# A hybrid encoder layer on eight cores: gate, attention divisor, own keys and the order of the query units rearranged

## The chip, the cores and the metric

The kernel runs on all 8 cores of one Trainium2 chip. There is one launch, and every core runs the same program on its own data; the cores exchange nothing. The metric is the device time of the slowest core in microseconds (us), a median of runs. Engines: PE is TensorE, DVE is VectorE, ACT is ScalarE, POOL is GpSimd, SP is SyncE, which here only issues DMAs.

## The reference, cut to what matters

One layer of an encoder trunk for 512 prompt frames and 32 sample frames, width 1024, all in float32:

```python
x = x + 0.5 * SwiGLU_1(rmsnorm(x))                  # 1024 -> 2816 -> 1024
h = rmsnorm(x)
gq, gk, gv, gr, glr, sq, sk, sv, gA, gB = split(h @ w_in)
la = log_sigmoid(glr @ w_gate_up + b_gate) / 16      # glr has 16 columns, la 4 heads x 128
# gated linear attention (GLA), 4 heads, keys 128, values 256:
#   S_t = diag(exp(la_t)) S_{t-1} + k_t^T v_t ;  o_t = q_t S_t
# sliding-window attention (SWA), 16 query heads, 2 key heads of 64, window 128, sinks:
#   p = exp(s - m) / (sum(exp(s - m)) + exp(sink - m)) ;  o = p @ v
m = sigmoid(gA) * (o_gla @ w_branch_gla) + sigmoid(gB) * (o_swa @ w_branch_swa)
x = x + m @ w_out
x = x + 0.5 * SwiGLU_2(rmsnorm(x));  y = rmsnorm(x)
```

Outputs are y, the GLA states of the prompt and of the sample, and the newest 128 key and value rows of both.

## The kernel before, in words

**Work of a core.** Core c owns 64 prompt frames (OWN). It computes the first feed-forward layer, the GLA keys and values and the gate for T = 512 columns, its own 64 frames last and all frames ahead of them before (zero where there are none), and takes the state ahead of its frames from them (step PS). On core 0 the sample's 32 frames stand at columns S0 to W0. Everything behind (queries, attention, merge, second feed-forward layer) runs on NO = 96 rows: 64 own and 32 of the sample. The state of the own frames is `state_o`, that of the sample `state_s`; all cores carry both.

**Precision.** A float32 product is made of three with rounded parts: high x high, high x low, low x high. For each unit of weights (128 x 1024, 512 KB) SP loads `raw`, ACT writes the high part `wH` (`split`, L905), and POOL or DVE the low part `wL` = raw - wH (L591, L1068). Units 1 and 3 of each block of queries, gates and outputs are "native": one product with the float32 weights straight from `raw`.

**Order.** `program_order` lists steps (L118 on): F1I (44 units), F1O (24), then `mixing_order` (L84), then F2I, F2O. Each engine walks the same list, each with its own code for a step, so a step's place in the list is its place in every engine's queue. Units are loaded by SP in order; a slot of `raw` comes free when its unit's low part is written, or, for a native unit, when PE has used it. From a few late units on, slots are added in memory that a named step frees (`FREED_BY`: the last AV, the last LV, the last PS, the last OX). ACT splits three units ahead. The low parts are POOL's for units 2 up to `U_LATE`; `low_on_pool` (L267) indexes the list of names with u - U_MIX, which is negative for u = 0 and 1: there it comes out as POOL for unit 0 and DVE for unit 1.

**Start.** PE runs eight float32 products on a zero tile `fs` as a warm-up, which DVE clears once the vectors have landed (L1116). Then `first_blocks` does the first two units as inputs arrive: high x high and, two column blocks behind, high x low of the inputs; all low x high of the weights come last. DVE writes the low inputs `hL` (L1122).

**Into the mixing part.** GLR computes the gate's 16 columns with a whole unit of 128 (24 products). Behind it on PE stands the norm's product, which waits for DVE's sum of squares (L1081). DVE then scales the own rows (hO), evicts GLR (L1238, one operation), the window keys SK with four copies into `kst_o` and `kst_s`, and the window values SV (L1241, L1242). At step VK ACT waits for SV's eviction, issues six output DMAs and only then splits the next unit. LG multiplies the gate with `gup` in float32, two records of PE each.

**Gated keys and queries.** After a GK block DVE writes `gk` (L1256) and copies 64 + 32 own columns of it to `kg` (`gather`, L1112, L1113). SQ is two blocks of four units; DVE evicts each to `junk` (also `qtok`) behind step LA in its queue, and PE's step QT (L663) turns it.

**Attention.** Six steps of SC (scores), EX (exponentials on ACT, with the sum of each row by accum_out), PR (turn the probabilities), AV (values, 64 columns a key head; DVE: sum plus sink, reciprocal L1347 on 128 x 2, scaling to `otok` L1348), OT (turn `otok`, copy to `osum`). After the last OT DVE makes `osHL`.

**GLA.** GP, GE, GX make decays; LV per head adds six levels into A; OX per head has five float32 products of 256 columns: A x values, own and sample queries x own and sample state, own and sample keys x values (the last two update the states). GN writes both states out from ACT's queue, 512 KB each.

## Time and profile before

| what | us |
|---|---|
| runs shown: median (lowest, highest) | 733.98 (733.65, 734.39) |
| the profiled execution's own time | 731.63 |
| its span on the slowest core | 729.8 |
| spans of the eight cores | 724.5 to 729.8 |
| PE busy, DVE busy, ACT busy, POOL busy | 705.6, 410.8, 246.6, 240.6 |

The profile is one execution, read on core 0, times from the first instruction. A row of the timeline gives start, duration, engine, line, operation, what is written from what, count, and in brackets the idle time before it and what ended that. Matmul ends are modelled, so the distance of two starts says what one costs. F1I and F1O run from about 28 to 387 us, the mixing part to about 615, the second feed-forward layer after that.

### The profile page before, as it was taken

Reading aid. Unit: us, or ns where it says so; the run is one execution under the profiler, and the core shown is the slowest. Engines: PE = TensorE matmul, PEld = TensorE weight load, DVE = VectorE, ACT = ScalarE, POOL = GpSimd, SP = SyncE. Lnnn points to the kernel's source line nnn. Section 1 sums busy time; section 2 is a strip of 40 time slices with the busy share of each in tenths; the row PEclk is TensorE's granted clock in tenths of the full one; section 3 lists DMA queues with packets and bytes.
Section 4 is the critical chain, followed back from the end, with each engine's and each line's share of the span. In section 5 each row is a group of like instructions: output and inputs, shape, how many; then the busy total and the mean of one; then the engine's idle time right before and its main releaser. Section 6 shows DMA issues by size and latency. Waiting matters only on the chain.

```text
span 729.8 us, 7959 instructions; the slowest of 8 cores (724.5 to 729.8 us)
## 1 busy us (share of the span) xinstructions
PE 705.6 (97%) x2993; PEld 514.7 (71%) x2993; DVE 410.8 (56%) x621; ACT 246.6 (34%) x312; POOL 240.6 (33%) x103
## 2 busy tenths in 40 slices
PE   7899999999999999999999998999999999999995
PEld 4688888888888888888888655777766645566663
DVE  4596645546546441121116476787952587798795
ACT  5442222222222213121222234343221334755574
POOL 1356444444544444434443443444332000000000
PEclk9999999999999999999999999999999999999999
DMA  8423332223223223332333345553767399999992
GB/s 273 138 86 116 98 104 88 90 92 108 86 88 112 80 80 104 85 104 79 109 97 120 131 144 161 157 144 87 231 184 222 93 313 326 343 318 341 319 339 97
DMA packets 33078, 114.69 MB, mean 157 GB/s; under 512 B 4352, under 2 KB 4960, under 8 KB 33040
## 3 DMA queue, kind: packets, MB, share of 16 engines
q1 hardware_dynamic: 30752, 110.00, 48.1%
q10 hardware_dynamic: 2288, 4.18, 2.0%
q8 instruction: 24, 0.39, 0.2%
q14 instruction: 14, 0.11, 0.1%
HBM read 112.56 MB, written 1.70 MB: 157 GB/s over the span
## 4 chain that ended last, share of the span: by engine, by line
PE 73%; DMA 13%; DVE 9%; ACT 2%; issue 2%; ACTq 0%; POOL 0%; SPq 0%; DVEq 0%
PE bank L597 71%; DMA raw<-f 10%; DMA raw<-mix 2%; DVE hL L1122 1%; DVE wL L1068 1%; DMA raw<-f1i 1%; DVE A L1407 1%; ACT wH L905 1%; DVE kg L1112 0%; PE bank L825 0%; PE bank L663 0%; DVE osHL L1059 0%; DVE gb L1295 0%; DVE kst_s L1059 0%; POOL wL L591 0%
## 5 line engine op out<-in xcount | busy, mean ns | idle before, releaser
L591 POOL TENSOR_TENSOR wL<-raw,wH 128x1024 fp32r<-128x1024 f32 (+1 forms) x99 | 240.4, 2432 | 313.6 <-ACT wH L905 313.5
L905 ACT ACTIVATE wH<-raw 128x1024 fp32r<-128x1024 f32 (+1 forms) x168 | 174.5, 1045 | 241.0 <-PE bank L597 127.3
L597 PE MATMUL bank<-hH,wH 128*128 128x512 f32 (+1 forms) x472 | 186.3, 398 | 0.3 <-POOL wL L591 0.3
L597 PE MATMUL bank<-hL,wH 128*128 128x512 f32 (+1 forms) x472 | 183.4, 391 | 2.7 <-DVE hL L1122 2.7
L597 PE MATMUL bank<-hH,wL 128*128 128x512 f32 (+1 forms) x472 | 182.0, 391 | 0.0
L597 PEld LDWEIGHTS bank<-hL,wH 128*128 128x128 f32 x472 | 88.4, 188 | 25.0 <-DVE hL L1122 3.5
L597 PEld LDWEIGHTS bank<-hH,wH 128*128 128x128 f32 x472 | 88.6, 188 | 23.3 <-issue 2.5
L597 PEld LDWEIGHTS bank<-hH,wL 128*128 128x128 f32 x472 | 88.5, 188 | 21.0
L1068 DVE TENSOR_TENSOR wL<-raw,wH 128x1024 fp32r<-128x1024 f32 x69 | 82.6, 1223 | 16.5 <-ACT wH L905 15.4
L597 PE MATMUL bank<-wH,hO 128*96 128x512 f32 x204 | 70.6, 427 | 1.1 <-DVE wL L1068 0.5
L597 PE MATMUL bank<-hidH,wH 128*128 128x512 f32 x176 | 69.5, 395 | 0.0
L597 PE MATMUL bank<-hidL,wH 128*128 128x512 f32 x176 | 69.5, 395 | 0.0
L597 PE MATMUL bank<-hidH,wL 128*128 128x512 f32 x176 | 69.5, 395 | 0.0
L1195 DVE TENSOR_TENSOR fp<-bank,rstd 128x512 f32<-128x512 f32 x22 | 15.2, 693 | 90.8 <-PE bank L597 90.7
L1205 DVE SCALAR_TENSOR_TENSOR xT<-bank,xT 128x512 f32<-128x512 f32 x8 | 5.5, 692 | 100.8 <-PE bank L597 100.8
L1199 DVE TENSOR_TENSOR fp<-fs,fp 128x512 f32<-128x512 f32 x22 | 52.4, 2381 | 0.7
L943 ACT ACTIVATE ft<-fg 128x512 f32<-128x512 f32 x22 | 13.9, 632 | 111.2 <-DVE fg L1192 111.1
L597 PEld LDWEIGHTS bank<-wH,hO 128*96 128x96 f32 x204 | 31.9, 162 | 21.7 <-issue 9.2
L597 PE MATMUL bank<-wL,hO 128*96 128x512 f32 x102 | 40.1, 393 | 0.0
L597 PEld LDWEIGHTS bank<-hidH,wH 128*128 128x128 f32 x176 | 33.0, 187 | 8.2
L597 PEld LDWEIGHTS bank<-hidL,wH 128*128 128x128 f32 x176 | 33.0, 187 | 8.0
L597 PEld LDWEIGHTS bank<-hidH,wL 128*128 128x128 f32 x176 | 33.0, 187 | 8.0
(241 smaller groups left out, 691.3 us busy)
## 6 DMA issues: line engine op xcount, KB each, us to landing
raw<-mix SPq DMA_DIRECT2D x75, 512.0 KB, 6.1
raw<-f SPq DMA_DIRECT2D x66, 512.0 KB, 17.7
raw<-f1i SPq DMA_DIRECT2D x44, 512.0 KB, 3.4
raw<-f1o SPq DMA_DIRECT2D x16, 448.0 KB, 3.3
raw<-f1o SPq DMA_DIRECT2D x8, 512.0 KB, 3.5
xT<-x ACTq DMA_DIRECT2D x2, 512.0 KB, 7.3
xT<-x SPq DMA_DIRECT2D x2, 512.0 KB, 11.7
tab<-table ACTq DMA_DIRECT2D x1, 626.5 KB, 7.5
```

The lines of the kernel that those rows point to most:

```text
L591: pool.tensor_tensor(low[:, 0:n], raw[RAW_SLOT[u][0]][:, 0:n], high[:, 0:n].bitcast(F32), ALU.subtract).then_inc(s_low_pool, 1)
L597: return pe.matmul(out, lhsT, rhs, start=start, stop=stop, skip_group_check=True)
L905: act.activation(wH[s][:, 0:n], raw[RAW_SLOT[u][0]][:, 0:n], ACT.Copy).then_inc(s_wH, 1)
L943: act.activation(ft[:, :], fg[:, :], ACT.Tanh, scale=0.5).then_inc(s_tanh, 1)
L1068: dve.tensor_tensor(part[:, 0:n], raw[RAW_SLOT[u][0]][:, 0:n], high[:, 0:n].bitcast(F32), ALU.subtract).then_inc(s_low_dve, 1)
L1122: dve.scalar_tensor_tensor(out=hL[:, k], in0=xT[:, k], scalar=vec[:, G_FFN1 + k:G_FFN1 + k + 1], in1=hH[:, k].bitcast(F32), op0=ALU.mult, ...
L1195: empty(dve.tensor_tensor(fp[:, :], out[:, :], rstd[:, :], ALU.mult), b)
L1199: link(dve.tensor_tensor(fp[:, :], fs[:, :], fp[:, :], ALU.mult))
L1205: empty(dve.scalar_tensor_tensor(out=xT[:, name], in0=out[:, :], scalar=0.25, in1=xT[:, name], op0=ALU.mult, op1=ALU.add), b)
L1407: m = dve.tensor_tensor(late, late, alev[0:NO, i, 0:n // 2].rearrange("p (a f) -> p a f", f=f), ALU.add)
```

## The change

The warm-up tile is cleared before the vectors are waited for, with seven products instead of eight; unit 0's low part goes to DVE; the first blocks take low weights as they go and the low inputs three blocks behind. The gate's unit holds 16 columns six times (48 high and 48 low by turns) and the `gate_up` rows six times, in 640 columns; GLR is 16 products with 96 columns of weights, its eviction three DVE operations, and LG one rounded product over 96 rows. Own keys `kg` are written from PSUM. The last unit of a query block stands ahead of LA. Attention values stand beside ones (`vkeys`), the sink's exponential is one more key, AV gives output and divisor with queries in the columns, DVE takes reciprocals of 64 x 128 and writes `osum`; OT goes. One state and one set of keys and queries per core, masked by tables, replaces own and sample.

```diff
-    u("GK1", ("LA", 0), ("LG", 1), "SQ0.3", ("DE", 0), ("SP", 1), "SQ1.0", "SQ1.1", ("QT", 0), ("KD", 0))
-    u("GK2", ("LA", 1), ("LG", 2), "SQ1.2", ("DE", 1), ("SP", 2), ("PT", 0), "SQ1.3", "GQ0.0", ("QT", 1), ("KD", 1))
+    u("GK1", "SQ0.3", ("LA", 0), ("LG", 1), ("DE", 0), ("SP", 1), "SQ1.0", ("QT", 0), "SQ1.1", ("KD", 0))
+    u("GK2", "SQ1.2", "SQ1.3", ("LA", 1), ("LG", 2), ("DE", 1), ("SP", 2), ("PT", 0), "GQ0.0", ("QT", 1), ("KD", 1))
...
-FIRST, WARM = 5, 8
+FIRST, WARM = 5, 7
...
-    return 2 <= u < U_LATE or (u < U_F2I and "." not in MIX_UNITS[u - U_MIX])
+    return 2 <= u < U_LATE or (U_LATE <= u < U_F2I and "." not in MIX_UNITS[u - U_MIX])
...
+                if u == U_MIX:
+                    gate = gate_columns(parts(u)[0], u)
+                    pool.wait_ge(s_wH, SPLIT_RANK[u])
+                    pool.tensor_tensor(gate[:, :, :, 1], gate_raw(u), gate[:, :, :, 0].bitcast(F32), ALU.subtract
+                                       ).then_inc(s_gate_low, 1)
+                    pool.wait_ge(s_gate_low, 1)
+                    pool.tensor_tensor(gup[:, :], gate_up_raw(u), gup[:, :].bitcast(F32), ALU.subtract
+                                       ).then_inc(s_low_pool, 1)
...
-                    if k >= 2:
-                        lows_of_x(k - 2)
+                    if k >= 1:
+                        low_of_w(0, k - 1)
+                    if k >= 2:
+                        low_of_w(1, k - 2)
+                    if k >= 3:
+                        low_of_x(k - 3)
+                low_of_w(0, KD - 1)
                 for k in (KD - 2, KD - 1):
-                    lows_of_x(k)
-
-                for u in range(2):
-                    pe.wait_ge(*parted(u))
-                    for k in range(KD):
-                        m = mm(banks[u][:, :], parts(u)[1][:, k * P:(k + 1) * P], hH[:, k], start=False,
-                               stop=(k == KD - 1))
-                    m.then_inc(s_unit, 1)
+                    low_of_w(1, k)
+                for k in range(KD - 3, KD):
+                    low_of_x(k)
...
+                elif kind == "GLR":
+                    out = bank_free(b)
+                    u, rows = units[0], 3 * 2 * GRANK
+                    pe.wait_ge(*parted(u))
+                    for k in range(KD):
+                        pe.wait_ge(s_h, KD + k + 1)
+                        gate = parts(u)[0][:, k * rows:(k + 1) * rows]
+                        mm(out[0:rows, :], gate, hH[:, k], start=(k == 0), stop=False)
+                        m = mm(out[0:rows, :], gate, hL[:, k], start=False, stop=(k == KD - 1))
+                    m.then_inc(s_unit, 1)
+                    norm(1)
...
-                    pe.wait_ge(s_mixin, 16 * 4)
-                    mm(bank_free(b)[:, :], gup[:, name * P:(name + 1) * P], glr[0:GRANK, :]).then_inc(s_att, 1)
+                    mm(bank_free(b)[:, :], gup[:, name * P:(name + 1) * P], glr[:, :]).then_inc(s_att, 1)
...
-                            m = mm(out[:, g * SHD:(g + 1) * SHD], pts[0:n, name % 2, g, i, :],
-                                   v[i][0:n, g * SHD:(g + 1) * SHD], start=(i == 0), stop=(i == 1))
+                            m = mm(out[:, g * P:(g + 1) * P], vkeys[0:n, v + i, g], pts[0:n, name % 2, g, i, :],
+                                   start=(i == 0), stop=(i == 1))
...
-                elif kind == "OT":
-                    pe.wait_ge(*emptied("AV", name))
-                    pe.transpose(bank_free(b)[:, 0:P], otok[:, :], ident).then_inc(s_att, 1)
...
-                    mm(out[0:NO, 0:GDV], qebo[:, name], state_o[:, name], start=False, stop=False)
-                    mm(out[0:NO, 0:GDV], qebs[:, name], state_s[:, name], start=False)
+                    mm(out[0:NO, 0:GDV], qeq[:, name], state[:, name], start=False)
                     out = bank_free(b + 1)
-                    mm(out[:, 0:GDV], kdTo[0:NO, name], v)
-                    mm(out[:, GDV:2 * GDV], kdTs[0:NO, name], v).then_inc(s_att, 1)
+                    mm(out[:, 0:GDV], kdTo[0:NO, name], v).then_inc(s_att, 1)
...
-                    act.wait_ge(s_unit, U_MIX)
-                    act.dma_start(gup[:, :], gate_up).then_inc(s_mixin, 16)
-                    act.dma_start(cvc[:, :], cache_v).then_inc(s_mixin, 16)
-                    act.dma_start(state_s[:, :, :], state_in).then_inc(s_state, 16)
+                    act.wait_ge(s_ones, 1)
+                    for g in range(SKV):
+                        act.dma_start(vkeys[:, 2, g, values(g)], cache_v[:, values(g)]).then_inc(s_vs, 16)
+                    act.dma_start(state[:, :, :], state_in).then_inc(s_state, 16)
...
-                       ACT.Exp, scale=SHD ** -0.5, bias=nmax[:, c:c + 1], accum_out=den[:, c:c + 1])
+                       ACT.Exp, scale=SHD ** -0.5, bias=nmax[:, c:c + 1])
...
-                    act.dma_start(o_state_p, state_o[:, :, :]).then_inc(s_out, 16)
-                    act.dma_start(o_state_s, state_s[:, :, :]).then_inc(s_out, 16)
+                    act.dma_start(o_state, state[:, :, :]).then_inc(s_out, 16)
...
+            dve.memset(fs[:, :], 0.0).then_inc(s_warm, 1)
+            dve.memset(gup[:, :].bitcast(F32), 0.0).then_inc(s_gate_zero, 1)
             dve.wait_ge(s_vec, 16)
-            dve.memset(fs[:, :], 0.0).then_inc(s_warm, 1)
...
+                        dve.memset(vkeys[:, :, :, :], 1.0).then_inc(s_ones, 1)
+                        dve.wait_ge(s_ones, 1)
+                        for i, c in ((1, OWN), (3, NS)):
+                            for g in range(SKV):
+                                dve.memset(vkeys[c:c + 32, i, g, values(g)], 0.0)
...
-                    empty(dve.tensor_tensor(glr[0:GRANK, :], out[0:GRANK, :], rstd[0:GRANK, :], ALU.mult), b)
+                    n = 3 * 2 * GRANK
+                    rows = slice(2 * GRANK, 2 * 2 * GRANK)
+                    link(dve.tensor_tensor(la2[1][0:n, :], out[0:n, :], rstd[0:n, :], ALU.mult))
+                    link(copy(glr[:, :], la2[1][0:n, :]))
+                    empty(dve.tensor_tensor(glr[rows, :], la2[1][rows, :], glr[rows, :].bitcast(F32), ALU.subtract), b)
...
-                    empty(dve.tensor_tensor(gk[:, name % 2], out[:, :], rstd[:, :], ALU.mult), b)
-                    gather(kg[:, name], gk[:, name % 2])
+                    dve.tensor_tensor(gk[:, name % 2], out[:, :], rstd[:, :], ALU.mult)
+                    dve.tensor_tensor(kg[:, name, 0:OWN], out[:, PRE:T], rstd[:, PRE:T], ALU.mult)
+                    empty(dve.tensor_tensor(kg[:, name, OWN:NO], out[:, S0:W0], rstd[:, S0:W0], ALU.mult), b)
...
-                    link(dve.tensor_tensor(rden, den[:, c], esum[:, c], ALU.add))
-                    link(dve.reciprocal(rden, rden))
-                    empty(dve.tensor_tensor(otok[:, :].rearrange("p (g d) -> p g d", g=SKV),
-                                            out[:, 0:P].rearrange("p (g d) -> p g d", g=SKV),
-                                            rden.unsqueeze(2).broadcast_to([P, SKV, SHD]), ALU.mult), b)
-                elif kind == "OT":
...
+                    for g in range(SKV):
+                        sums = out[values(1 - g), g * P:(g + 1) * P]
+                        m = dve.reciprocal(rden[values(g), g * P:(g + 1) * P], sums)
+                    link(m)
+                    for g in range(SKV):
+                        m = dve.tensor_tensor(dst[values(g)],
+                                              out[values(g), g * P:(g + 1) * P].rearrange("p (j t) -> p j t", t=t),
+                                              rden[values(g), g * P:(g + 1) * P].rearrange("p (j t) -> p j t", t=t),
+                                              ALU.mult)
+                    empty(m, b)
                     if name == NSTEP - 1:
                         all_parts(osHL, s_os)
```

Beside these: VK's eviction writes six parts instead of three, PS adds to the masked state instead of copying, KT has one scaled copy instead of two, OX one state update instead of two, and in GX one masked product replaces two.

## Rows read from the trace of the kernel before

**Rows 1.** The chain that ended last, in order of time: start, duration, what.
```profile
34.50 358.40 PE bank L597 x1536
```

**Rows 2.** One stretch of the attention: length, busy PE, PEld, DVE, ACT, POOL, granted clock, DMA share, GB/s.
```profile
459.40:526.40 67.00, 65.91 (x327) 48.19 (x325) 56.24 (x146) 22.41 (x42) 29.66 (x12) 1.00 0.54 156
```

**Rows 3.** The DMA queue's waits from 555 us on: us in total, times, longest.
```profile
SPq L568 <- DVE state_o L1321: 16.2, 1, 16.2
```

**Rows 4.** A stretch of the feed-forward tail, columns as in rows 2.
```profile
600.00:640.00 40.00, 38.05 (x145) 20.95 (x144) 28.36 (x42) 22.11 (x27) 0.00 (x0) 1.00 1.00 334
```

**Rows 5.** Timeline of the first 28 us: PE, POOL, ACT, DVE.
```profile
4.93 8.71 PE L597 MATMUL norm_bank<-fs 128*128 128x512 f32 x16 [4.93 <-DVE fs L1116]
...
10.57 2.36 POOL L591 TENSOR_TENSOR wL<-raw,wH 128x1024 fp32r<-128x1024 f32 x1 [10.12 <-ACT wH L905]
...
11.01 1.04 ACT L905 ACTIVATE wH<-raw 128x1024 fp32r<-128x1024 f32 x1
...
11.14 2.35 DVE L1122 SCALAR_TENSOR_TENSOR hL<-xT,vec,hH 128x512 fp32r<-128x512 f32 x1 [6.26 <-ACT hH L926]
...
13.41 1.21 DVE L1068 TENSOR_TENSOR wL<-raw,wH 128x1024 fp32r<-128x1024 f32 x1
...
14.54 8.97 DVE L1122 SCALAR_TENSOR_TENSOR hL<-xT,vec,hH 128x512 fp32r<-128x512 f32 x7
...
27.88 0.40 PE L597 MATMUL bank<-hH,wH 128*128 128x512 f32 x1
```

**Rows 6.** Timeline from the last F1O eviction to GK1: DVE, POOL, ACT, PE.
```profile
388.65 0.75 DVE L1075 SCALAR_TENSOR_TENSOR hL<-xT,vec,hH 128x512 fp32r<-128x512 f32 x1
389.32 3.50 DVE L1081 TENSOR_TENSOR sqsum<-sqsum,sqs 128x512 f32<-128x512 f32 x2
...
399.15 4.78 POOL L591 TENSOR_TENSOR wL<-raw,wH 128x1024 fp32r<-128x1024 f32 x2 [6.89 <-ACT wH L905]
...
399.62 0.68 DVE L1238 TENSOR_TENSOR fs<-bank,rstd 16x512 f32<-16x512 f32 x1
...
400.83 0.84 DVE L1059 TENSOR_SCALAR kst_o<-kT 64x192 f32<-64x192 f32 x1
401.60 2.38 DVE L1059 TENSOR_SCALAR kst_s<-kT 64x32 f32<-64x32 f32 x1
...
408.51 1.06 ACT L905 ACTIVATE wH<-raw 128x1024 fp32r<-128x1024 f32 x1 [8.49 <-DVE vkeys L1254]
...
412.18 0.47 PE L597 MATMUL bank<-hH,wH 128*128 128x512 f32 x1 [0.33 <-POOL wL L591]
```

**Rows 7.** DVE groups of the attention by line: names, shapes, count | busy us, mean ns | idle before.
```profile
L1346 DVE TENSOR_TENSOR small<-small 128x2 f32<-128x2 f32 x6 | 2.8, 464 | 2.9 <-PE bank L597 2.7
...
L1347 DVE RECIPROCAL small<-small 128x2 f32<-128x2 f32 x6 | 1.0, 166 | 0.2
...
L1348 DVE TENSOR_TENSOR otok<-bank,small 128x128 f32<-128x128 f32 x6 | 1.7, 291 | 0.2
...
L1297 DVE TENSOR_SCALAR small<-gb 128x1 f32<-128x1 f32 x4 | 0.6, 154 | 0.1
```

**Rows 8.** Timeline of the gated keys and queries: PE, POOL, DVE.
```profile
417.93 1.12 PE L597 MATMUL bank<-fs,gup 16*128 16x512 f32 x2
...
418.84 2.22 DVE L1112 COPY kg<-gk 128x64 f32<-128x64 f32 x1
...
424.81 0.56 PE L663 MATMUL bank<-tab,junk 96*128 96x96 f32 x4 [0.77 <-DVE junk L1059]
...
430.45 4.70 POOL L591 TENSOR_TENSOR wL<-raw,wH 128x1024 fp32r<-128x1024 f32 x2 [0.90 <-ACT wH L905]
...
439.76 0.55 PE L663 MATMUL bank<-tab,junk 96*128 96x96 f32 x4 [2.62 <-DVE junk L1059]
```

**Rows 9.** Timeline of PE in OX0 and at LV2.
```profile
523.85 0.59 PE L597 MATMUL bank<-state_s,qebs 128*96 128x256 f32 x2
...
526.41 1.22 PE L597 MATMUL bank<-lev 128*96 128x32 f32 x12 [1.10 <-DVE vtmp L1262]
```

173 lines of the change are left out of this document (103 added, 70 removed).

## The prediction, made before the changed kernel was run

> **What bounds the kernel now.** I read the chain of waits first, then the timeline where PE stands idle, then the DMA queue's waits. In the chain one row of 1536 PE products fills 358.40 us [rows 1]: 358.40/1536 = .2333 us each, without a gap. So the feed-forward layer in front goes at PE's pace, and only what makes PE start earlier helps there. In the mixing part PE is busy 65.91 of 67.00 us of the stretch read [rows 2]; what it loses are single waits for DVE or POOL, which the timeline gives in brackets. Further on the bound changes. SP stands once, for 16.2 us, on the last eviction of step PS (L1321) [rows 3], because the slots that the next weights go into are freed by it; afterwards the DMA share is 1.00 at 334 GB/s, with PE waiting for weights [rows 4]. So the tail starts when the last PS is evicted. A microsecond that PE gains before it moves the whole tail; one gained after it is worth nothing; bytes that leave the tail are worth their transfer.
>
> All terms are against the profiled execution, 731.63 (span 729.8 and 1.8 around it). It stands 2.35 below the median of 733.98, and I carry this distance over unchanged.
>
> **1. Start: -4.3** (-3.8 to -4.5). The warm-up waits 4.93 for a clear that itself waits for the vectors, and its 16 records take 8.71 [rows 5]. Cleared first, with 14 records (8.71 x 14/16 = 7.6), it ends near 9. Then the first two units need unit 1's high part, at 11.01 + 1.04 = 12.05. From there 48 products x .2333 = 11.2 end at 23.3, if nothing is late. The last low input comes at 14.54 + 8.97 = 23.51 now. Unit 0's low part moves to DVE, ahead of the other inputs (+1.2, an estimate by half of POOL's 2.36); in exchange the first low input, 2.35 beside POOL's 2.36, falls to the .75 of an undisturbed one [rows 5, 6], -1.6. That is 23.1, two products behind it 23.6. Before, the next unit's first product stood at 27.88 [rows 5]: -4.3. Everything up to the mixing part follows at PE's pace.
>
> **2. The thin gate: 0** (0 to -1.9). It has 16 products instead of 24 (8 x .2333 = 1.87), but behind it on PE stands the norm's product, and that waits for DVE's sum of squares, 389.32 + 3.50 = 392.82 [rows 6], which is itself held by POOL's work on a feed-forward unit that the change leaves. So PE waits where it multiplied.
>
> **3. Entry to the mixing part: +2.1** (-.3 to +2.6). The gate's eviction, one operation of .68 at 399.62, becomes three in a chain. The second and third read only SBUF. An operation of that kind beside POOL's low parts (4.78 for two, from 399.15) shows what happens: the copy of 64 x 32 took 2.38, and that of 64 x 192 .84 [rows 6]; with .15 and .35 as estimated prices undisturbed (.154 is one column [rows 7]) 2.7 of this is waiting. So the second operation ends with POOL's first (about 401.5) and lets POOL's second in, and the third runs behind that, to about 405.1 instead of 400.3: +4.8. The collisions of the window keys' copies, 2.7, are then behind POOL and go. What waits in DVE's queue behind the eviction is SK, SV, and on them VK, ACT's split at 408.51, POOL's low part and GK1 at 412.18, where PE already waits for it (.33) [rows 6]. +4.8 - 2.7 = +2.1. The lower end is no such chain at all, with the .33 gone; the upper adds .5 for the operations' order. VK's six small parts and the clearing of `vkeys` run while DVE waits for POOL: 0, or some 1 us if it does not.
>
> **4. Queries ahead of LA: -3.4.** QT waits .77 and 2.62 for `junk` [rows 8]; its eviction now stands ahead of LA's operations. What is late next are the low weights of GK3: POOL ends its pair at 430.45 + 4.70 = 435.15, GK3 begins behind QT, at 440.1. Take off 3.4, and .7 for LG twice, and it begins at 435.3: it just holds. The bounds are 0 and -3.4.
>
> **5. LG: three x -.72 = -2.2.** One LG costs 1.12 for two records [rows 8], of which some .17 overlap the next (a product's row is .40 long at .2333 distance [rows 1, 5]): .95, against .2333 for one rounded product. LG0 lies in the wait of part 3.
>
> **6. Own keys from PSUM: 0.** The copy that took 2.22 beside POOL [rows 8] now reads PSUM, some .2. On PE nothing waits for `kg` until GX; what waited on DVE behind it is already in part 4.
>
> **7. Attention: 0** (0 to +2.5). PE: the records of AV stay eight; OT goes, little. DVE counts. Removed per step: .464 (sum of divisor), .166 (reciprocal), .291 (scaling) and OT's copy, as large [rows 7]: 1.21, x 6 = 7.3, and one of KT's two copies, .7. Added: 12 reciprocals of 64 x 128 and 12 products of .29. The trace has a reciprocal of two columns only: .166 [rows 7]. If all of this grows with columns, 128 cost 10.6; if none does, .29 like a plain operation. An operation on one column takes .154 [rows 7], so the second and the division make .012, about 6.5 ns a column: .153 + 128 x .0065 = 1.0, which I take, as the nearer row. Then 12 x 1.0 + 3.5 - 8.0 = +7.5 of DVE, in a stage where it has 67.00 - 56.24 = 10.76 free [rows 2]: hidden on average. The cover ends at 1.27 a reciprocal.
>
 By that the cover would be used up to .6 us, and the sum nearer 724; the row above speaks for slightly less, and cannot separate the two.
>
> **8. LV2: +.3** (-1.1 to +1.0). PE waits 1.10 for DVE [rows 9]. OX0's shorter PE work (two of its pairs) is swallowed there. The ends are the wait gone, and a whole reciprocal (1.0) more of DVE ahead of it; in between I take little, since the last step of the attention stands some blocks ahead.
>
> **9. OX1 and OX2: -1.7.** One state and one update less: a pair of records of 256 columns is .59 long [rows 9], .42 without overlap; two pairs, two heads, 4 x .42. OX3 stands behind the last PS.
>
> Up to the last PS: -4.3 + 2.1 - 3.4 - 2.2 + .3 - 1.7 = **-9.2**.
>
> **10. Bytes in the tail: -1.6.** One state of 524,288 bytes instead of two is written there: .524 MB at 334 GB/s [rows 4] = 1.57.
>
> At nothing: the thinner unit of the gate (192 KB less, behind the feed-forward weights); ACT's and POOL's splits of it, where both wait; the exponentials without sums on ACT; PS's operation with the old state (.48 for .43); ACT's six DMA issues at VK and six at the front, as many as before. Without that cover each is under half a microsecond.
>
> Sum: -9.2 - 1.6 = -10.8; 731.63 becomes 720.8, the median **723.2**.
>
> **Rivals.**
> (a) *The queries' wait turns into a wait for weights.* GK3's low part holds by some tenths only (part 4); freed slots, landing, split and POOL stand in line. Nothing of the 3.4 would come: 726.6. Against: the same slots are freed earlier too.
> (b) *DVE's order binds in the attention.* The free 10.76 is an average; a reciprocal of 1.2, or two standing ahead of a GV eviction that PE needs, costs up to 2.5: 725.7. For: the wait at LV2 shows DVE at its limit there.
> (c) *Collisions fall out better.* No chain of part 3 (-2.4) and no wait at LV2 (-1.1): 719.7.
> (d) *The tail does not follow.* If the DMA tail is set by something other than the last PS, only its bytes count: 732.4. Against: the 16.2 us of SP on exactly that eviction.
> (e) *Slower: the reciprocal is the price.* With 27 ns a column, inside my bounds, it takes 3.5; 12 x 3.5 + 3.5 - 8.0 - 10.76 = +26.7 on the path: 749.9. It makes the kernel slower than before from 12 r - 15.3 = 10.8, that is 2.2 us each. Against: two columns cost .012 over a plain operation.
>
> **Chances.** Forecast .55, (a) .17, (b) .12, (c) .08, (d) .05, (e) .03. The best ends of all terms but part 2 sum to -4.5 -.3 -3.4 -2.2 -1.1 -1.7 -1.6 = -14.8, 719.2, and OT's records some tenths more: 718.5. The worst without (d) and (e), with part 4 at 0, sum to -3.8 + 2.6 - 2.2 + 2.5 + 1.0 - 1.7 - 1.6 = -3.2, 730.8; that all of them meet is unlikely, so I take 718.5 to 729.0, leaving out (d), (e) and a few hundredths of the rest. A measurement of this kernel tells some .2% (1.5 us) from no change. Faster by more: all but (e) and most of (d), .93; within it .04; slower .03.
>
> **What would show it.** Unit 2's first product near 23.6; a wait of PE for DVE ahead of the norm's product, as long as the products saved; the third operation of the gate's eviction ending behind POOL's second low part; no wait for `junk` at QT, and GK3 without a wait for POOL; a reciprocal row of 64 x 128 near 1.0; the last PS about 9 earlier, the full DMA from there, and one state write. Wrong it would be first by a first product later than 25, a reciprocal above 1.3, or low weights awaited at GK2 or GK3.

## The result, and the profile after

The changed kernel is slower: 737.31 us against 734.05 (medians of 15 runs each on one chip). The ratios leave out the runs that a lower clock on some cores disturbed, five of these 15 and every one of e17 and e18 below. The median of the other ten is 736.2; the ratio is 1.0039, with a 95% interval of 1.0024 to 1.0055. The forecast was 723.2, in a range of 718.5 to 729.0. So some 13 us of gain are missing, and the sign is wrong.

The profiled execution of the changed kernel spans 729.2 us on core 0, the core whose rows stand ahead of the prediction, and 733.3 on core 4, its slowest. Cores differ by some microseconds, so I set marks side by side as means over the eight cores of each trace: the start of an operation in the core's timeline, added up over the cores and divided by eight. Single cores lie up to 4 us on either side of these means.

| mark | before | changed | difference | the forecast's sum up to here |
| --- | --- | --- | --- | --- |
| unit 2's first product | 27.45 | 25.86 | -1.6 | -4.3 |
| GK1's eviction | 417.84 | 420.28 | +2.4 | -2.2 |
| GK3's eviction | 445.16 | 443.00 | -2.2 | -7.0 |
| GV0's eviction | 458.51 | 459.55 | +1.0 | -7.8 |
| GV4's eviction | 524.14 | 527.81 | +3.7 | -7.8 |
| the last PS's eviction | 576.60 | 579.99 | +3.4 | -9.2 |
| last instruction | 727.40 | 729.41 | +2.0 | -10.8 |

Three stretches are to be explained: the start (2.7 us missing), the way to GK1 (1.9 more lost than forecast), and above all GK3 to GV4, where the forecast gains .8 and the kernel loses 5.9. The tail follows the last PS, and is 1.4 shorter.

The start, timeline of PE on core 0 of the changed kernel:

```profile
1.46 8.08 PE L626 MATMUL norm_bank<-fs 128*128 128x512 f32 x14 [1.46 <-DVE fs L1162]
11.05 0.49 PE L626 MATMUL bank<-hH,wH 128*128 128x512 f32 x1 [1.52 <-ACT hH L972]
12.12 1.84 PE L626 MATMUL bank<-hH,wH 128*128 128x512 f32 x3 [0.57 <-ACT wH L951]
...
24.79 0.39 PE L626 MATMUL bank<-hH,wH 128*128 128x512 f32 x1
```

and stretches of the same core, columns as in [rows 2], two at the start and two around LV2:

```profile
12.00:16.00 4.00, 3.88 (x10) 2.94 (x11) 4.00 (x6) 3.95 (x8) 0.00 (x0) 0.58 1.01 391
16.00:20.00 4.00, 4.00 (x19) 3.21 (x18) 2.15 (x4) 3.56 (x6) 2.38 (x1) 1.00 1.02 349
...
526.00:530.00 4.00, 1.26 (x13) 1.26 (x14) 3.69 (x13) 0.00 (x0) 0.00 (x0) 1.00 0.37 127
530.00:534.00 4.00, 4.00 (x12) 2.75 (x11) 3.79 (x8) 1.57 (x3) 2.04 (x1) 0.60 0.01 2
```

The warm-up ends at 9.54 and unit 1's high part is used at 12.12, as forecast; but PE stands idle 1.52 and .57 in between, and the granted clock of the next stretch is .58: most of it was run at the lower of the two levels, and holds 10 products where the next one holds 19. Around LV2 it is the same: idle first, then .60. In the kernel before the warm-up reached to 13.64 [rows 5]. Core 6 of the same execution is the control: it had much the same idle times (1.52 and .45), its clock stayed at 1.00, and its unit 2 begins 11.5 us behind unit 1's high part, for the forecast's 23.6 - 12.05 = 11.55; the mean of the eight cores is 13.0.

The way into the mixing part, timeline of core 0 of the changed kernel:

```profile
391.21 1.13 PE L626 MATMUL norm_bank<-sqsum,tab 128*128 128x512 f32 x2 [1.81 <-DVE sqsum L1128]
...
391.98 0.91 DVE L1202 MEMSET vkeys<- 128x1024 f32 x1 [0.16 <-issue]
392.96 0.42 DVE L1206 MEMSET vkeys<- 32x64 f32 x4
...
397.87 2.46 DVE L1221 COPY hO<-osum 128x192 f32<-128x192 f32 x1
...
401.23 1.65 DVE L1106 TENSOR_SCALAR glr<-fg 96x512 fp32r<-96x512 f32 x1
402.91 0.68 DVE L1293 TENSOR_TENSOR glr<-fg,glr 32x512 fp32r<-32x512 f32 x1
...
412.24 0.47 PE L626 MATMUL bank<-hH,wH 128*128 128x512 f32 x1 [1.59 <-POOL wL L620]
```

PE waits for the norm as forecast (1.81). The gate's three operations are there, the second held (1.65, against .42 on cores where POOL stood still), the third not. New is a copy for hO that stands 2.46 beside POOL, where its like took .25; it is pushed into POOL's way by the clearing of `vkeys` (.91 and .42), which I had put at nothing.

Behind GK3, timeline of DVE, POOL and PE, core 0 of the changed kernel:

```profile
451.53 1.98 DVE L1397 SCALAR_TENSOR_TENSOR small<-small 128x2 f32<-128x2 f32 x1
453.55 2.28 DVE L1399 TENSOR_TENSOR small<-vec,small 128x2 f32<-128x2 f32 x1
455.75 0.68 DVE L1106 TENSOR_SCALAR junk<-bank 96x512 f32<-96x512 f32 x1
456.46 2.16 DVE L1359 TENSOR_TENSOR kdec<-kdec,gk 128x448 f32<-128x448 f32 x1
...
451.08 7.06 POOL L620 TENSOR_TENSOR wL<-raw,wH 128x1024 fp32r<-128x1024 f32 x3 [5.23 <-ACT wH L951]
...
456.48 0.55 PE L692 MATMUL bank<-tab,junk 96*128 96x96 f32 x4 [2.17 <-DVE junk L1106]
...
460.42 1.16 PE L626 MATMUL bank<-pts,vkeys 128*128 128x128 f32 x8 [2.00 <-DVE pts L1404]
```

This is the place to look at. POOL writes three low parts without a gap, 7.06 us, and three DVE operations whose inputs lie in SBUF take 1.98, 2.28 and 2.16 in that time; two of them are on 128 x 2 elements. In the kernel before the same three had all begun before POOL did:

```profile
453.49 0.16 DVE L1336 SCALAR_TENSOR_TENSOR small<-small 128x2 f32<-128x2 f32 x1
453.69 0.16 DVE L1338 TENSOR_TENSOR small<-vec,small 128x2 f32<-128x2 f32 x1
...
454.48 0.63 DVE L1301 TENSOR_TENSOR kdec<-kdec,gk 128x448 f32<-128x448 f32 x1
...
454.77 2.60 POOL L591 TENSOR_TENSOR wL<-raw,wH 128x1024 fp32r<-128x1024 f32 x1 [7.99 <-ACT wH L905]
```

A scan in DVE's queue ahead of them (L1353, 128 x 512) was held as well: 3.29 at 443.64, for 1.23 before. PE waits 2.17 at GT, which turns the gated queries (`junk`), and 2.00 at the first AV, which needs the turned probabilities (`pts`). All PE waits from 441 to 530 in the changed kernel, us in total, times, longest:

```profile
PE bank L626 <- DVE pts L1404: 4.3, 3, 2.0
PE bank L626 <- DVE vtmp L1320: 2.9, 1, 2.9
PE bank L692 <- DVE junk L1106: 2.2, 1, 2.2
PE bank L626 <- DVE osum L1416: 0.9, 1, 0.9
PE bank L870 <- ACT probs L1068: 0.2, 1, 0.2
```

That is 10.5 us, against the single 1.10 of before [rows 9]. The stretch of [rows 2] and the reciprocals' group now:

```profile
459.40:526.40 67.00, 61.96 (x304) 44.49 (x304) 63.31 (x136) 19.48 (x28) 24.36 (x10) 1.00 0.45 144
```

```profile
L1413 DVE RECIPROCAL sqs<-bank 64x128 f32<-64x128 f32 x12 | 11.5, 955 | 1.5 <-PE bank L626 1.3
```

A reciprocal costs .955, where 1.0 was taken. DVE is busy 63.31 of 67.00, up 7.1 from [rows 2], where +7.5 had been worked out. Both terms look right, but busy time counts the time in which an operation is held (e13 takes the two apart), and PE was busy 3.95 less in this stretch.

One more row, from the chain that ended last, of the changed kernel (core 4):

```profile
32.46 354.25 PE bank L626 x1512
```

354.25/1512 = .2343 us a product, not .2333 [rows 1]. Nothing in the prediction has this. From unit 2's first product to the last eviction of F1O every one of the eight cores takes 361.0 us, where it took 359.5: 1.5 of the 1.9 lost on the way to GK1 are this pace.

### The profile page after: what moved, and what is told of

It reads as the page before. It is cut to its first block, busy times and chain, and to the rows that moved or that the text cites. A ratio compares the mean times of both kernels' runs of the same rounds, so it can differ in the third digit from the quotient of the medians.

```text
span 733.3 us, 7877 instructions; the slowest of 8 cores (726.2 to 733.3 us)
## 1 busy us (share of the span) xinstructions
PE 704.9 (96%) x2957; PEld 513.8 (70%) x2957; DVE 421.6 (57%) x625; ACT 245.0 (33%) x301; POOL 237.2 (32%) x103
## 4 chain that ended last, share of the span: by engine, by line
PE 69%; DVE 14%; DMA 11%; issue 3%; ACT 2%; POOL 1%; SPq 0%; DVEq 0%; ACTq 0%
PE bank L626 68%; DMA raw<-f 7%; DMA raw<-mix 2%; DVE wL L1115 2%; DMA raw<-f1i 1%; DVE A L1469 1%; DVE sqs L1413 1%; ACT wH L951 1%; POOL wL L620 1%; DVE gb L1353 1%; DVE small L1397 1%; DVE lev L1429 0%; DVE sqsum L1128 0%; DVE hO L1221 0%; DVE ft L1351 0%
## 5 line engine op out<-in xcount | busy, mean ns | idle before, releaser
L620 POOL TENSOR_TENSOR wL<-raw,wH 128x1024 fp32r<-128x1024 f32 (+1 forms) x97 | 234.7, 2425 | 318.4 <-ACT wH L951 318.2
L626 PE MATMUL bank<-hH,wH 128*128 128x512 f32 (+2 forms) x472 | 189.1, 403 | 3.3 <-POOL wL L620 1.6
L626 PE MATMUL bank<-hL,wH 128*128 128x512 f32 (+2 forms) x472 | 183.9, 393 | 0.0
L626 PEld LDWEIGHTS bank<-hH,wH 128*128 128x128 f32 (+1 forms) x472 | 89.3, 189 | 27.7 <-issue 3.8
L626 PEld LDWEIGHTS bank<-hL,wH 128*128 128x128 f32 (+1 forms) x472 | 89.3, 189 | 22.5 <-issue 1.7
L1250 DVE TENSOR_TENSOR fp<-fs,fp 128x512 f32<-128x512 f32 x22 | 54.7, 2485 | 0.7
## 6 DMA issues: line engine op xcount, KB each, us to landing
xT<-x SPq DMA_DIRECT2D x2, 512.0 KB, 12.4
```

What stands on the lines that cost most here:

```text
L620: pool.tensor_tensor(low[:, 0:n], raw[RAW_SLOT[u][0]][:, 0:n], high[:, 0:n].bitcast(F32), ALU.subtract).then_inc(s_low_pool, 1)
L626: return pe.matmul(out, lhsT, rhs, start=start, stop=stop, skip_group_check=True)
L1250: link(dve.tensor_tensor(fp[:, :], fs[:, :], fp[:, :], ALU.mult))
```

## The experiments

In the order in which they ran; runs of one call share their runs of the kernel before. "Ratio" is to the kernel before, with its 95% interval; a difference of two ratios is given in us of 734. The theories: (1) PE's new idle times let TensorE's clock fall; (2) the reciprocals stand in DVE's queue ahead of what PE waits for; (3) POOL's low parts hold DVE's operations, more of them since PE runs ahead; (4) the new layout slows PE's products. Their rivals stand in each expectation. "Both mends" are ten warm-up products and the addresses of before (e2, e6); the "base" is both mends with the old attention (e7).

**Is PE's pace the chip's?** The kernel before, unchanged.

> The kernel before, unchanged, on the chip of the next three runs. It tells whether PE's pace belongs to the kernel or to the chip: the profile shown of before has a product every .2333 us in the first feed-forward layer, that of the changed kernel one every .2343. If the pace belongs to the chip, this profile has the same distance as the other three of this call, whichever value that is; if the changed program causes it, this one has .2333 and they have .2343, and 1600 products would explain 1.6 us of the loss. The time should be within 734 +- 3.

The chain's row of this profile is 358.40 for 1536 again, while all three variants of the changed kernel on that chip have .2343. The pace belongs to the program.

**The start.** Edit:

```diff
-FIRST, WARM = 5, 7
+FIRST, WARM = 5, 10
```

> The changed kernel with ten warm-up products instead of seven, so that PE is busy until unit 1's high part is there (about 12.8 us). Theory 1 (the clock): PE's idle time between the warm-up and the first products lets the granted clock fall to the lower level for 3.4 or 6.8 us, at a cost of 1.7 to 3.4; with ten the clock stays at the upper level from the first product, unit 2's first product comes at 23.6 instead of 24.8 to 26.7, and the time falls by 1.5 to 2.5 us against the changed kernel, to a ratio near 1.001. Rival (the mixing part gives it back): the start is earlier, but the time behind GV0 is set by something else, and the total falls by less than .7.

Ratio 1.0009 (.9997 to 1.0022): 2.2 us come back; the two intervals just clear each other. Unit 2's first product stands at 24.37 (mean of the cores), 3.1 earlier than before and 1.5 earlier than in the changed kernel. The same stretch of core 0 as above:

```profile
12.00:16.00 4.00, 3.44 (x14) 2.60 (x15) 4.00 (x7) 4.00 (x7) 0.00 (x0) 1.00 0.99 385
```

PE is busy less of these four microseconds than in the changed kernel (3.44 against 3.88), and gets 14 products instead of 10 into them. The clock is 1.00 on all eight cores from 8 to 28 us. Unit 1's high part is there at 12.76 (mean), as in the changed kernel (12.88); from there to unit 2 it is 11.6 us instead of 13.0. Theory 1 holds for the start.

**The reciprocals.** Edit (the divisor's other columns are left out):

```diff
-                        m = dve.reciprocal(rden[values(g), g * P:(g + 1) * P], sums)
+                        m = dve.reciprocal(rden[values(g), g * P:g * P + 8], sums[:, 0:8])
```

> The changed kernel with each of the 12 reciprocals done on 8 columns instead of 128; the other columns of the divisor are left out. DVE loses 12 x .75 = 9 us of work in the attention, nothing else moves. Theory 2 (the reciprocals stand in DVE's queue ahead of what PE waits for): PE's waits for pts (.7 to 1.6 each) and the 2.9 at LV2 shrink, the dips of the clock behind them go, and the time falls by 4 us or more, to a ratio of .998 or less. Rival (collisions of DVE with POOL's low parts at 441 to 460 decide, ahead of the first reciprocal): the wait of 2.0 ahead of the first AV stays, and the time falls by less than 2.

Ratio .9955 (.994 to .9969), 6.2 us less than the changed kernel; the last PS is evicted at 574.36 instead of 579.99. So DVE's work in the attention is on the path. But GV0 stays (459.49 against 459.55), with the wait for junk ahead of it (2.15 on core 0): what is lost there is not the reciprocals' doing. The rival's own sign, the wait at the first AV, decides nothing: .47 to 2.60 over the cores, for .46 to 2.20 in the changed kernel. Each theory is right for one part.

**The attention of before.** The edit puts back what the diff ahead of the prediction takes out of EX, PR, AV, OT, VK and the order; all else stays changed.

```diff
-                        m = dve.reciprocal(rden[values(g), g * P:(g + 1) * P], sums)
...
+                    link(dve.tensor_tensor(rden, den[:, c], esum[:, c], ALU.add))
+                    link(dve.reciprocal(rden, rden))
...
+                elif kind == "OT":
```

> The changed kernel with the attention of the kernel before (values of 64 columns, sums on ACT, divisor and scaling by rows, OT back in its places), all other parts changed. Theory 2: DVE has 7.5 us less to do than in the changed kernel, and the clearing of vkeys (1.3 us ahead of the gate's eviction) goes; 5 us or more come back, to a ratio near .997. Rival (collisions decide): 2 us or less come back, and the waits for junk and pts at 455 to 461 stay. If the whole loss against the forecast of 723 (some 14 us) lies in the attention, this run is at 723 to 726.

Ratio .998 (.9966 to .9994), 4.3 us back: between the two expectations. The waits for junk and pts at 455 to 461 stay (2.16 and 1.28 on core 0).

**The clock in the mixing part.** Edit, beside ten warm-up products:

```diff
+            def fill(n):
+                for i in range(n):
+                    mm(norm_bank[:, :], hH[:, 0, 0:P], hH[:, 0])
...
+                    fill(7)
...
+                    fill(8)
...
```

> The changed kernel with ten warm-up products, and with spare products (results unused) put where PE waits: 7 ahead of the norm's product at GLR, 8 ahead of GT (the wait of 2.2 for junk), 4 ahead of the first AV, 9 ahead of LV2; each .234, so that no wait is filled beyond its length by much. Theory 1 (the clock): PE's waits of about 2 us are followed by a granted clock of .5 for 3.4 or 6.8 us, 1.7 or 3.4 us each; filled, the dips in the mixing part go (from some 4 us a core to under 1), and the time falls by 2 to 3 against the ten warm-up products alone (ratio 1.0009), to .997 or less. Rival (the dips cost nothing, since the work that follows waits for DVE anyway): the dips go and the time stays within .2%, or grows by the fill.

Ratio 1.0001 (.9989 to 1.0014) against 1.0009: not told apart. The mean granted clock of a core is .995 to .998, for .990 to .995 in e2; the last PS comes 1.6 earlier (577.15 against 578.73), but the total does not show it. So the clock at the start costs 2.2 us, and what it costs behind it is under 2 and not settled.

**The addresses.** Edit, beside ten warm-up products:

```diff
+        whole.at += 2176
         X, XSIZE = whole.at, KD * T * 4
```

> The changed kernel with ten warm-up products and 2176 unused bytes per partition ahead of xT, so that xT, hH, hL and all behind them lie at the addresses of the kernel before. The kernel before on its chip had a product every .2333 in the first feed-forward layer, the changed kernel and all its variants on the same chip one every .2343. Theory 4 (the layout): the address of what PE reads sets the pace, this run has .2333 again, and falls by 1600 to 1900 products x .00095 = 1.5 to 1.8 us against the ten warm-up products alone (1.0009), to .9985. Rival (the pace comes from PE's program itself, its order or its place in memory): .2343 stays, and the time with it.

The chain's row of this run:

```profile
29.90 352.80 PE bank L627 x1512
```

352.80/1512 = .2333: where PE's operands lie sets the pace, and from unit 2 to the last eviction of F1O it is 359.5 us again on every core. The last PS comes 1.4 earlier (577.34). The ratio, 1.0006 (.9992 to 1.002), does not show it. The theory holds for the pace; its worth in the total is not resolved.

**These with the attention of before.**

> As the run before, with the attention of the kernel before as well. Theories 1, 2 and 4 together: the old attention gave 4.3 us back on the changed kernel, ten warm-up products 2.2, the addresses 1.5 if theory 4 holds: 737.0 x (.998 - .0030 - .0021) comes out at a ratio near .993. If the gains hang on the same wait they don't add up, and it stays at .996 to .998.

Ratio .9932 (.9919 to .9944): the gains add up, as expected. This is already faster than both kernels; but GK3 to GV0 still takes 16.4 us, where before took 13.4.

**Reciprocals on ScalarE**, beside both mends:

```diff
+                elif kind == "AV":
+                    act.wait_ge(*filled("AV", name))
...
+                                           ACT.Ln)
+                    link(m)
...
+                                           ACT.Exp, scale=-1.0)
...
-                        m = dve.reciprocal(rden[values(g), g * P:(g + 1) * P], sums)
+                    dve.wait_ge(s_rd, name + 1)
```

> Ten warm-up products, the addresses of before, the changed attention, but the divisor's reciprocal made by ScalarE as exp(-ln(sum)): per step two Ln from PSUM and two Exp of 64 x 128, some .25 to .3 us each, 1.1 a step where ACT is busy a third of the time; DVE keeps the two products. Theory 2: DVE is as free as with reciprocals of 8 columns (ratio .9955 there), and with the other two the ratio is .990 to .992, faster than both kernels. Rival: DVE now waits for ACT, whose steps stand behind splits, and holds back the evictions behind it in its queue: no better than the old attention.

Ratio .9997 (.9985 to 1.001), no gain: the rival. DVE's products in the attention, core 0:

```profile
L1428 DVE TENSOR_TENSOR osum<-bank,sqs 64x128 f32<-64x128 f32 x12 | 3.5, 289 | 10.7 <-ACT sqs L1082 10.5
```

10.5 us of waiting take the place of 11.5 us of reciprocals; the evictions behind them in DVE's queue are as late as with the reciprocals on DVE (GV4's at 525.09, for 525.24 in e6).

**POOL's low parts left out.** Edit, beside both mends (from GK3 on only 64 of 1024 columns are written; PE and DVE do all their work):

```diff
-                    n = unit_cols(u)
+                    n = 64 if U_MIX + MIX_UNITS.index("GK3") <= u < U_LATE else unit_cols(u)
```

> The changed kernel with ten warm-up products and the addresses of before (ratio 1.0006); POOL writes the low parts of its units from GK3 on for 64 of 1024 columns only, the rest of these low parts is left out. PE and DVE do all they did. Theory 3 (collisions): between GK3 and GV0 DVE's operations on SBUF (2.0, 2.3 and 2.2 us for .16, .16 and .63) stand behind POOL's low parts, which now come three in a row there; without them DVE is 5 us earlier at GV0, PE's waits for junk and pts at 455 to 461 go, and the distance from GK3's to GV0's eviction falls from 16.8 us to 13.4, as before; with those at LV the time falls by 4 us or more, to a ratio of .995 or less. Rival (DVE's own work sets it): the distance stays above 15.5, and the time falls by less than 2.

Ratio .9795 (.977 to .9821): 15.5 us less than 1.0006. GK3 to GV0 falls from 16.8 to 12.4. The DVE operations of 1.98, 2.28 and 2.16 above, here:

```profile
449.38 0.16 DVE L1398 SCALAR_TENSOR_TENSOR small<-small 128x2 f32<-128x2 f32 x1
449.58 0.16 DVE L1400 TENSOR_TENSOR small<-vec,small 128x2 f32<-128x2 f32 x1
...
450.37 0.63 DVE L1360 TENSOR_TENSOR kdec<-kdec,gk 128x448 f32<-128x448 f32 x1
```

and all that PE waits for from 441 to 530 on core 0:

```profile
PE bank L871 <- ACT probs L1069: 0.3, 1, 0.3
```

Theory 3 holds, and by far more than expected. The reciprocals are all there, .955 each, and PE waits for none. A shorter low part is also ready earlier, for PE and for the slot it frees; whether that is the gain, the cut in four below tells.

**The query order undone**, on the base with the old attention:

```diff
-    u("GK1", "SQ0.3", ("LA", 0), ("LG", 1), ("DE", 0), ("SP", 1), "SQ1.0", ("QT", 0), "SQ1.1", ("KD", 0))
+    u("GK1", ("LA", 0), ("LG", 1), "SQ0.3", ("DE", 0), ("SP", 1), "SQ1.0", "SQ1.1", ("QT", 0), ("KD", 0))
...
```

> Base: the changed kernel with ten warm-up products, the addresses of before and the attention of before (ratio .9932). Here the last query units stand behind LA again, as in the kernel before. GK3's eviction comes about 3 us later (the waits for junk at QT come back). Theory 3 (the gain is given back between GK3 and GV0): GV0 and all behind it stay, the time is within .15% of the base. Rival (the new order is worth what it saves at QT): 2.5 us or more slower, a ratio of .9965 or more.

Ratio .9929 (.9905 to .9954) against .9932: nothing. GK3's eviction comes 4.3 later (443.69 against 439.41), GV0's only .5 (456.30 against 455.77). What the new order saves at QT is given back before GV0.

**Gated queries earlier:**

```diff
-("SC", 0), "GQ0.2", ("SC", 1), ("EX", 0),
-      "GQ0.3", ("KD", 2))
+("SC", 0), "GQ0.2", ("EX", 0),
+      "GQ0.3", ("SC", 1), ("KD", 2))
```

> The same base (.9932); the last unit of the gated queries and its eviction stand ahead of the second step of scores, so that DVE evicts junk before that step's softmax (1.5 us and its collisions). If the wait of 2.2 for junk at GT is what gives the queries' gain back: it goes, GV0 comes 1.5 to 2 us earlier against GK3 (14.5 instead of 16.4), and the ratio is near .991. Rival: the wait moves to the first AV (pts), which stands behind the same work, and nothing comes back.

Ratio .9906 (.9875 to .9937), not told apart from .9932. The wait for junk goes, and core 0 waits 2.92 for pts at the first AV: moved, as the rival said, though GK3 to GV0 falls to 14.7.

**The gate's second and third operation later**, beside that: they stand behind the first eviction of `xt` (step XI), and LG waits for the second.

```diff
-                    pe.wait_ge(*emptied("GLR", 0))
+                    pe.wait_ge(*emptied("XI", 1))
...
```

> As the run before, and the second and third operation of the gate's eviction stand behind SK, SV and the first XI in DVE's queue. Theory: these two hold SV, ACT's split and GK1 by some 2 us; GK1's eviction against GLR's falls from 19.5 us to 17.5 to 18.5, and the ratio by .001 to .002 below the run before. Rival: PE waits for POOL's low part at GK1 anyway, and nothing changes.

Ratio .9932 (.9908 to .9956): no gain. GK1 does not come earlier (416.26 against 415.62); the wait moves to LG, which on core 1 stands 2.05 behind XI.

**The kernel before without POOL's low parts**, the same edit:

```diff
-                    n = unit_cols(u)
+                    n = 64 if U_MIX + MIX_UNITS.index("GK3") <= u < U_LATE else unit_cols(u)
```

> The kernel before with POOL's low parts from GK3 on written for 64 of 1024 columns (the rest of them left out). The same removal took 15.5 us from the changed kernel with ten warm-up products and the addresses of before. Theory 3 (the change moves DVE to its limit, so that collisions count that were covered before): the kernel before gains 2 to 6 us only, a ratio of .992 to .997, and the changed kernel would be the faster one by 8 us without collisions. Rival (the collisions cost both the same, and the difference between the kernels has nothing to do with them): 13 us or more, a ratio under .983.

Ratio .9933 (.9905 to .9962), 4.9 us, a third of what the changed kernel gets from it. Collisions are in both kernels; the change has made them three times as dear. How is read from DVE's busy time in both runs, from GV0's to GV4's eviction on core 0, e13 and then e9, columns as in [rows 2]:

```profile
459.60:522.88 63.28, 63.28 (x316) 46.35 (x314) 44.13 (x142) 21.49 (x42) 4.02 (x11) 1.00 0.43 140
454.24:516.10 61.86, 61.48 (x309) 44.73 (x308) 53.72 (x141) 21.19 (x32) 3.53 (x11) 1.00 0.40 140
```

So DVE's own work grew from 44.1 to 53.7 us there (on every core within .2). With POOL's work in place it was busy 57.9 of 65.6 before and 62.8 of 68.3 in the changed kernel (means of the cores): 13.7 and 9.0 of that were holding. From GK3 to GV0 its own work is 8.7 in both, and the holding 1.8 before and 7.4 in the changed kernel. In sum DVE is held about as long as before (15.5 and 16.4); but it has less room, and more of the holding stands where PE waits next. With most of POOL's work left out of both, the changed kernel, with its two mends, is the faster one by .9795/.9933, 1.4% or some 10 us (7 to 13 by the two intervals): about what the prediction had forecast.

**POOL's operations cut in four**, nothing left out:

```diff
+                    step = n // 4 if u > U_MIX - 4 else n
+                    for c in range(0, n, step):
+                        m = pool.tensor_tensor(low[:, c:c + step], raw[RAW_SLOT[u][0]][:, c:c + step],
+                                               high[:, c:c + step].bitcast(F32), ALU.subtract)
...
```

> The changed kernel with ten warm-up products and the addresses of before (1.0006); POOL writes each low part of the mixing part in four operations of 256 columns instead of one of 1024, nothing left out. Theory 3: DVE waits behind one operation of some .75 us instead of one of 2.4, so its stalls of 2.0 to 2.3 fall to .8 or less; GK3 to GV0 falls from 16.8 us to 14 to 15, and the ratio to .985 to .992. Rival (DVE loses the same time in more and shorter waits, and POOL takes 3.0 for 2.4): the distance stays over 16, and the ratio over .997.

Ratio .9841 (.9819 to .9863), 724.23 us: every product, eviction and low part is done, and 1.65% (12.1 us) goes. Timeline of core 0, the same DVE operations, and POOL:

```profile
448.07 0.30 DVE L1401 SCALAR_TENSOR_TENSOR small<-small 128x2 f32<-128x2 f32 x1
448.40 0.66 DVE L1403 TENSOR_TENSOR small<-vec,small 128x2 f32<-128x2 f32 x1
...
449.69 1.23 DVE L1363 TENSOR_TENSOR kdec<-kdec,gk 128x448 f32<-128x448 f32 x1
...
447.61 2.83 POOL L623 TENSOR_TENSOR wL<-raw,wH 128x256 fp32r<-128x256 f32 x4 [1.79 <-ACT wH L955]
```

POOL takes longer (2.83 for a unit, .77 an operation), DVE waits .5 where it waited 2. So it is not an earlier low part that helps. PE's waits from 441 to 530 on core 0:

```profile
PE bank L630 <- DVE vtmp L1324: 1.4, 1, 1.4
PE bank L874 <- ACT probs L1072: 1.2, 1, 1.2
```

2.6 us instead of 10.5. The last PS comes at 568.06, 8.5 earlier than in the kernel before; the forecast's sum was 9.2, but the same cut takes 3.0 from the kernel before as well (e16). From GK3 to the last PS the clock is 1.00 on all eight cores, where it was .95 to 1.00 in e6: a part of the gain, under 2 us by e5, is the clock that no longer falls behind PE's waits.

**The same cut in the base with old attention and gated queries early.**

> The attention of the kernel before, gated queries early (ratio .9906), with POOL's low parts in four. If only DVE's amount of work matters besides, this stays ahead of the run before by some 2 us; if the changed attention is as good once DVE is not held, the two are equal within .2%. The ratio by theory 3 is .980 to .987.

Ratio .9808 (.9787 to .983), 721.90 us, the fastest version of the study that computes everything. Against e14 the intervals of the ratios overlap, but both ran in one call, and their runs do not (721.61 to 722.95 here, 723.80 to 725.65 there): the changed attention is some 2.3 us worse than the old one, with the gated queries' place in it. PE waits for nothing from 441 to 530 on core 0 here.

**The same cut in the kernel before.**

> The kernel before with POOL's low parts of the mixing part in four operations. By theory 3 it gains less than the changed kernel does: 1 to 4 us, a ratio of .995 to .999. If it gains as much as the changed kernel, the collisions are no part of what the change lost.

Ratio .995 (.9932 to .9968): 3.7 us, less than the 12.1 of the changed kernel, as expected. The last PS comes at 573.65. With the cut in both, the changed kernel with its two mends is ahead by 5.6 at the last PS and by .9841/.995, 1.1% or 8 us, in the total.

**The cut alone, and the reciprocals again.** The edits are those of e14, and that of e3 on top of e14 (the divisor's other columns left out).

> The changed kernel, and one edit: POOL's low parts of the mixing part in four operations. Theory 3: the ten warm-up products were worth 2.2 us and the addresses under .5, so the ratio is 1.0039 - .0165 = .987 (.985 to .990), clearly faster than before. Rival (the three mends need each other): .993 or more.

> The changed kernel with ten warm-up products, the addresses of before and POOL's low parts in four (.9841), and reciprocals on 8 columns instead of 128 (the other columns of the divisor are left out). Without the cut, this removal took 6.2 us. If DVE had room for the reciprocals and only the waits behind POOL used it up, as the prediction's term 7 had it, it takes under 2 us now (.982 or more). Rival: DVE's own work binds in any case, and it takes 4 us or more (.979 or less).

There is no ratio, and the total stays untested. But from GK3's to the last PS's eviction the granted clock is 1.00 on cores 0 to 5 in both traces. These six take 127.4 us there in e17 (mean; 126.7 to 128.2), where the eight cores of the changed kernel took 137.0 (132.1 to 140.4): the cut alone gives 9.6 us in this stretch. In e18 they take 124.5 (124.1 to 124.9), against 127.0 in e14 (126.3 to 128.0): the reciprocals still cost about 2.6, half of the 5.6 that e3 took from the last PS. That lies between the two expectations.

## Why the prediction was wrong

**The step that failed is the cover in part 7**: "hidden on average", since DVE had 67.00 - 56.24 = 10.76 us free [rows 2]. The reciprocal was priced rightly (.955 for 1.0), the cover was not there. DVE's own work from GV0 to GV4 grew by 9.6 (e9 against e13) for +7.5, and the free time was one core's: as a mean of the cores it is 65.6 - 57.9 = 7.7 before, in which 13.7 of the busy time is holding by POOL. And idle time in a window is no cover for work that stands at fixed places in a queue, when single operations of that queue are held for 2 us at a time by another engine. Rows with that price stood in front of me: 2.38 for a copy of 64 x 32 [rows 6], 2.22 for 128 x 64 [rows 8]. I priced them where they stood and not where the change would make new ones. One even stood in the sum, as work that goes: .464 for the sum of the divisor [rows 7] is a mean of four at .16 and two, at 462.81 and 491.88, that took 1.00 and 1.14; six times the difference is 1.8 of the 2.1 that the added work was too low. Where hardly anything is held, the cover does hold: 53.7 of 61.9, and PE waits for no reciprocal (e9). Rival (b) named the right engine, at up to 2.5 us; e3 measured 6.2.

At the last PS 12.6 us are missing: 2.7 at the start, 1.9 up to GK1, .2 to GK3, 6.7 from there to GV4 and 1.1 behind it.

**Part 4** has the saving right and its successor wrong. GK1 to GK3 fell by 4.6 (parts 4 and 5 up to there: 4.8). I named GK3's low weights as what is late next; it was DVE at GT and the first AV, held behind three low parts in a row (e9), and 3.2 of it was gone at GV0 (3.8 in e10). Rival (a) had the price, 3.4, with another mechanism.

**Part 1**: the sum of products was right where the clock held (11.6 from unit 1's high part to unit 2 in e2, forecast 11.55). The high part itself came at 12.76 as a mean of the cores, for the 12.05 read on one, so that the start gives 3.1 with ten warm-up products and not 4.3. What failed is the sentence that the warm-up "ends near 9" and PE then waits to 12: the wait was taken as free. It costs TensorE's clock, .58 in the stretch behind it, 1.4 us up to unit 2 and 2.2 in the total (e2). The Trainium skill (TensorE: Matmul & The Clock Gate, Part 1: The HAM clock gate) says that an idle array falls back to 1.2 GHz and has to be kept busy to leave it; the trace agrees, and my prediction should have weighed this rule, since it speaks against a shorter warm-up.

**Part 2** was right (1.81 of waiting for 1.87 saved). **Part 3** came out near its +2.1, partly by luck: from the last eviction of F1O to GK1 the cores take 33.4 us for 30.9, +2.6. The second operation was held as forecast and the third not; instead the clearing of `vkeys`, put at 0 to 1, pushed another copy into POOL's way. With the old attention, which clears nothing, it is 32.1 in e7, +1.3. The other 1.5 lost up to GK1 are the pace of the products, a term that the sum does not have. **Part 5** and **part 6** held (one record in LG; 128 x 64 own keys in .21). **Part 8** was outside its bounds: 2.94 on core 0 for 1.10. DVE's making of `osHL`, ahead of it, took 3.13 for .96, and its updates of A 3.48 and 2.94 for six, again beside POOL; these had been held before too (5.68 for six at 519.12). **Part 9** was high: from PS1's to the last PS's eviction 44.93 became 44.38, and 43.84 with the cut (e14), so 1.1 of the 1.7. **Part 10** is not resolved: from the last PS to the end 49.4 us, against 50.8 and 49.9 in two profiles of the kernel before.

**Rival (d)** fell: in e9 the last PS came 11.2 earlier than in e6 and the end 12.7. **Rival (e)**, the only slower one, had the wrong mechanism: the reciprocal's price was as forecast.

That the parts were mostly right is seen where the holding is taken out of both kernels: with the start and the addresses mended and POOL's low parts left out of both, the last PS is 8.4 earlier in the changed one (e9 against e13) for the forecast's 9.2; with the cut in four in both it is 5.6 (e14 against e16). What is left open: how much the clock behind the start and the pace cost in the total (each under 2 us, neither told apart), and why the old attention is still ahead when DVE is held less; the 2.6 that the reciprocals still cost (e18) would cover it, but which wait of PE they lengthen then was not traced.

## What to carry to other kernels

Free time of an engine in a window covers added work only if nothing holds its single operations; look for operations whose duration jumps (.16 to 2.28) beside another engine's long ones, count how many of them the change lets run there, and cut the long operation before adding work to the engine that waits. When a change makes PE faster, ask for each wait that it removes which queue is then behind, and for each new idle time of 2 us what the clock does after it. Compare the distance of two products in both profiles: a shifted layout can change the pace of all of them.

## What the runs showed that I had not expected

- **DVE behind POOL.** Operations with their inputs in SBUF take 1.98 to 2.28 instead of .16 beside a POOL operation of 2.35, and .30 and .66 beside POOL operations of .77. The Trainium skill (SBUF — State Buffer, SBUF: two separate sides) says that a DVE operation with two inputs in SBUF, or in a two-port mode, and a POOL operation take a shared port pair as a lock, held for the whole instruction by whichever began first; the trace agrees (each of the three above ends with a low part of POOL), and the cut in four is the use of it. Operations that read PSUM are not held: .68 for junk at 455.75, and .95 to .96 for every reciprocal on the eight cores, the 53 that ran beside POOL as the 43 that did not.
- **Pace by address.** The same products cost .2343 with the operands 2176 bytes per partition lower, and .2333 at the addresses of before (e1, e6). Which operand and which boundary it is was not tried.
- **The lower clock level** came after idle times of PE of 1.1 to 3.3 us (once after .72) in the changed kernel, and not after others of 1.4 to 2.7; it differs from core to core.
